# Output-side weights cast from DRAM to DRAM ahead of their use, instead of in the weight ring of the first output block

### Which function is being tuned?

```python
h = modulate(rmsnorm(x, norm_mix), sh_m, sc_m); hc = ...(ctx)      # x (4096, 1024) per core, ctx (256, 1024)
u, g, q, k, v, ga, gb = split(h @ w_in)
lru = bidirectional_rglru(dw_conv(u))           # two scans per channel group, gates by block-diagonal matmuls
ya = (lru * gelu(g)) @ w_out_lru                # 1280 x 1024
yb = block_attention(q, [k_ctx; k], [v_ctx; v]) @ w_out_attn    # 8 heads, 4096 queries, 4352 keys
x = x + g_m * ((sigmoid(ga) * ya + sigmoid(gb) * yb) @ w_out)
x = x + g_f * ((silu(hn @ w_gate) * (hn @ w_up)) @ w_ffn_out)   # hidden 2816; weights arrive in f32
```

### What was edited?

The casts leave the ring. A new `w_cast` issues, on GpSimd's queue, a casting DMA from the f32 weight in DRAM straight to the bf16 scratch in DRAM. Four tiles follow each of the recurrence's last 8 lines (32 tiles); the other 30 go one at every fourth item from the start of attention. A register made of the last operation issued (`lrun`) or of the exponential of an item (`xrun`) is given to each cast as something to wait for. All output blocks, block 0 too, load bf16 tiles from the scratch on SyncE's queue, each after its cast; the stores from the ring are gone.

```diff
+    lrun = Reg()
+    xrun = Reg()
+    wc = {"n": 0}
+
+    def w_cast(reads):
+        if wc["n"] < len(wtiles_of_block):
+            src, dst, n, reg = wtiles_of_block[wc["n"]]
+            S.add("pool", lambda e: e.dma_start(out=dst, in_=src), reads, [reg], dma=True, dur=n * 128 * 6 / 230e3, lat=2.2)
+            wc["n"] += 1
+
     gw_load(0)
...
             g_fill(m, 2 if d == 0 else 0)
             window(li)
             gw_load(li + 2)
+            if li >= 12:
+                for _ in range(4):
+                    w_cast([rXC[m][0], lrun])
+            lrun.w = S.ops[-1]
...
-    def w_store(upto):
-        while wst["stored"] < min(upto, NB):
-            k = wst["stored"]
-            src, dst, n, reg = wseq[k]
-            slot = wring[k % NW]
-            dma("sp", dst, slot.t[:, 0:n], reads=[slot.r], writes=[reg])
-            wst["stored"] += 1
-
     def w_issue():
...
-        if k < NB:
-            dma("pool", slot.t[:, 0:n], src, writes=[slot.r])
-            w_store(k - 2)
-        else:
-            w_store(NB)
-            dma("sp", slot.t[:, 0:n], dst, reads=[reg], writes=[slot.r])
+        dma("sp", slot.t[:, 0:n], dst, reads=[reg], writes=[slot.r])
         wst["issued"] += 1
...
         x_item(i)
+        if i % 4 == 0:
+            xrun.w = pts[i + 1].r.w
+            w_cast([xrun])
         state["i"] = i
```

### What does the profiler show before the change?

The page is one execution under the profiler, slowest core; times in us unless marked ns, Lnnn a source line. Parts: engine busy times, 40 slices in busy tenths (PEclk is TensorE's granted clock), DMA queues, the critical chain, the costliest instruction groups (busy, mean ns, idle before and its releaser), DMA issues.

```text
span 3922.9 us, 51792 instructions; the slowest of 8 cores (3898.7 to 3922.9 us)
## 1 busy us (share of the span) xinstructions
PE 3493.4 (89%) x15292; PEld 1468.3 (37%) x15292; DVE 2840.9 (72%) x3024; ACT 2215.4 (56%) x2499; POOL 782.3 (20%) x721
## 2 busy tenths in 40 slices
PE   5788877888889867789989999999999999999989
PEld 2343433332323322234433444443443444443434
DVE  1577776575665559988787788788788788788732
ACT  1444545888887657646545546546546546546410
POOL 1466763000000000050021030030040040040030
PEclk8898988988989889999999999999999999999999
DMA  8455535656666781177753352352352352352354
GB/s 211 125 170 163 161 123 151 149 135 150 146 144 170 209 215 31 26 165 176 157 162 108 102 166 90 106 171 83 106 171 85 104 175 79 112 172 74 110 182 139
DMA packets 298400, 537.06 MB, mean 137 GB/s; under 512 B 31120, under 2 KB 144016, under 8 KB 297872
## 3 DMA queue, kind: packets, MB, share of 16 engines
q1 hardware_dynamic: 262656, 459.94, 39.7%
q0 software_dynamic: 26256, 57.03, 8.9%
q10 hardware_dynamic: 9216, 16.78, 1.1%
HBM read 459.18 MB, written 114.56 MB: 146 GB/s over the span
## 4 chain that ended last, share of the span: by engine, by line
PE 70%; DVE 9%; ACT 8%; issue 7%; DMA 5%; POOL 1%; DVEq 0%; SPq 0%; ACTq 0%; POOLq 0%
PE psq L468 70%; DVE acc L474 5%; ACT tmp L459 2%; ACT pt L459 2%; ACT L459 1%; DMA rb<-RD 1%; DVE xo L482 1%; DMA x<-XC 1%; DMA wm<-w_mod 1%; ACT hT L459 1%; DVE xt L474 1%; ACT ab L459 1%; DVE tm L474 1%; DVE qa L482 0%; ACT gg L459 0%
## 5 line engine op out<-in xcount | busy, mean ns | idle before, releaser
L459 ACT ACTIVATE pt<-psq 128x1024 bf16<-128x1024 f32 x1088 | 1103.1, 1023 | 886.4 <-PE psq L468 796.8
L474 DVE TENSOR_TENSOR acc<-acc,pt 128x1024 f32<-128x1024 f32 x960 | 1227.8, 1279 | 256.3 <-ACT pt L459 212.4
L468 PE MATMUL psq<-mt,wr 128*128 128x512 bf16 x3328 | 813.0, 379 | 16.2 <-ACT mt L459 8.5
L468 PE MATMUL psq<-pt,Vt 128*128 128x512 bf16 x2176 | 654.8, 380 | 92.9 <-ACT pt L459 87.4
L468 PE MATMUL psq<-qh,KT 128*128 128x512 bf16 x2176 | 657.2, 380 | 30.6 <-DMA qh<-Q 30.6
L468 PE MATMUL psq<-hT,wt 128*128 128x512 bf16 x1664 | 429.3, 411 | 107.9 <-ACT gg L459 90.1
L468 PEld LDWEIGHTS psq<-mt,wr 128*128 128x128 bf16 x3328 | 319.8, 98 | 432.7 <-issue 66.9
L468 PEld LDWEIGHTS psq<-pt,Vt 128*128 128x128 bf16 x2176 | 195.4, 98 | 404.9 <-issue 216.0
L468 PE MATMUL psq<-aT,wr 128*128 128x512 bf16 x1408 | 332.0, 379 | 0.7 <-DVE ost L482 0.3
L468 PEld LDWEIGHTS psq<-qh,KT 128*128 128x128 bf16 x2176 | 212.7, 98 | 290.8 <-issue 35.9
L468 PE MATMUL psq<-xc,gw 128*128 128x512 bf16 (+3 forms) x936 | 282.2, 389 | 12.6 <-DMA xc<-XCB 10.4
(11 more groups left out here) (116 smaller groups left out, 3897.5 us busy)
## 6 DMA issues: line engine op xcount, KB each, us to landing
wr<-WFI SPq DMA_DIRECT2D x154, 512.0 KB, 3.8
x<-XC SPq DMA_DIRECT2D x80, 512.0 KB, 6.4
wr<-WFO SPq DMA_DIRECT2D x112, 352.0 KB, 3.1
xc<-XCB SPq DMA_DIRECT2D x144, 256.0 KB, 5.8
wm<-w_mod SPq DMA_DIRECT2D x20, 1024.0 KB, 6.3
XC<-xo SPq DMA_DIRECT2D x80, 228.0 KB, 2.4
wr<-WOL SPq DMA_DIRECT2D x56, 320.0 KB, 5.0
xt<-xT SPq DMA_DIRECT2D x8, 2048.0 KB, 11.7
```

What stands on the lines that cost most here:

```text
L459: return S.add("act", lambda e: e.activation(out=out, in_=in_, func=func, **kw), reads, writes, dur=0.11 + 0.000833 * fsz(out) + 0.09 * na ...
L468: return S.add("pe", lambda e: e.matmul(out, lhsT=lhsT, rhs=rhs, start=start, stop=stop), reads, writes, dur=d, lat=0.3)
L474: return S.add(eng, lambda e: e.tensor_tensor(out=out, in0=in0, in1=in1, op=op), reads, writes, dur=edur(eng, fsz(out), 1.13e-3))
```

### How long did it take before?

| | |
|---|---|
| time, median of 3 | 3946.91 us (3929.89 to 4344.06) |
| profiled execution | 3924.45 us, span 3922.9 us on core 7 (others 3898.7 to 3912.5) |
| PE / DVE / ACT / POOL busy | 89% / 72% / 56% / 20% of the span |
| chain that ended last | PE 70%, DVE 9%, ACT 8%, issue 7%, DMA 5% |
| DMA queue of GpSimd (q0) | 26256 packets, 57.03 MB, 8.9% of 16 engines' span |
| DMA queue of SyncE (q1) | 262656 packets, 459.94 MB, 39.7% |

### What did the forecast say?

Attention was taken as bound by PE where an output block runs inside an attention block, looser with output block 0. 20 - 2 - 12 gave some 6 us gained: 3939 us, range 3905 to 3982, within 2% at 0.92.

### What happened to the run time?

The kernel needs nearly the same time, 0.43% more.

| | before | after |
|---|---|---|
| time, median of 20 | 3945.62 us | 3964.98 us |
| after / before | | 1.0043, 95% interval 1.0022 to 1.0064 |
| profiled execution, slowest core's span | 3922.9 us | 3954.5 us |
| PE / DVE / ACT / POOL busy | 89 / 72 / 56 / 20% | 88 / 72 / 56 / 20% |
| end of the recurrence (start of the first KT load) | 1415.5 us | 1460.0 us |

The kernel became slower by 0.43%, about 17 us; this ratio compares fast runs alone, because in the others the cores of one die, or of both, ran at a lower granted clock. The last four rows are medians over the eight cores of one profiled execution of each kernel. KT are attention's keys. The rows are markers of where the time went: the recurrence gives away 44.5 us, the block with output block 0 returns 22, attention block 0 is unchanged.

A forecast was written before the change was run, and what follows sets the result against it.

The forecast's parts named there:

- the third term: Late recurrence: 32 casts delay loads of the convolved stream and gate weights queued behind them on GpSimd's queue; 12 us lost.
- The amount of traffic: Late recurrence: 32 casts write 11 MB, an estimated 70 us of all 16 DMA engines, at block 0's queue rate.
- its own rows: Profile rows of the late recurrence: DMA already at 0.75 to 0.85, PE and ACT not full.
- in the less loaded part: Late recurrence: cast groups, each waiting for the last of the group before, start as soon as line 12 ends.
- The gain at output block 0: Attention block carrying output block 0: 15 us between stretches plus a few us of looseness into the next block; about 20 gained.
- Attention block 0: First attention block: DVE busy 167.46 of 184 us, DMA at 0.09, so its 30 casts are nearly free; 2 us lost.
- The rival that was named: Recurrence and first attention block: DRAM-to-DRAM casts at half rate, 60 to 100 us lost, about 4020 us; slower by over 2%: 0.07.

### Why was the prediction wrong?

The forecast was 3939 us, some 6 us faster than before; measured was a ratio of 1.0043 (1.0022 to 1.0064), 3964.98 us, 17 us slower. The time lies inside the range of 3905 to 3982 us, but on the other side of the kernel before. The sum had three terms: 20 us gained in the attention block that carries output block 0, 2 us lost in attention block 0 to 30 of the casts, 12 us lost in the late recurrence to the other 32.

**Main cause of the outcome: the casts placed in the late recurrence delay its end by 44.5 us (1415.5 to 1460.0 us, median of eight cores), and the block with output block 0 gives back only 22.** The step that failed is the third term: 12 us were forecast. Some 30 of the 44.5 us are the casts' bytes, which make the recurrence's own loads land late; about 15 are the order of instructions and the places in the queues.

- The amount of traffic was forecast well: the 32 casts were to need some 70 us of all 16 DMA engines; in 1090 to 1300 us the GpSimd queue's share rose from 11.4 to 46.1%, which over 210 us is 73 us. What failed was the stretch that it was set against. The prediction put the 70 us into 350 us with 100 us idle, hence mostly hidden (its own rows, at shares of 0.75 to 0.85, leave 52 to 88). All casts went out between 1092 and 1273 us, and from 1090 to 1300 us the kernel before leaves only 33% of 210 us idle, 69 us. The share before and the casts' together come to about 1.0.
- What gave way were the recurrence's loads on SyncE's queue. A step's 512 KB f32 load, which has two buffers, landed after 14.2 us instead of 7.3, and VectorE waited 61.4 us for these loads in that stretch instead of 35.0; the chain that ended last holds four loads of 11 to 22 us. The prediction looked for the delay in loads that queue behind casts on GpSimd's queue; the four are not on that queue. With the casts moving a sixteenth of their bytes, in the same order of PE, DVE, ACT and GpSimd, the load landed after 7.0 us and the recurrence ended at 1430.1 us.
- The same bytes cost little when spread. With the same 32 casts issued one at a time over 16 lines, from 658 to 1267 us, the same 21.24 MB on that queue in the recurrence, the recurrence ended at 1424.0 us instead of 1460.0 and the kernel took 0.9946 (0.9925 to 0.9967) of the time before. The prediction saw that the groups wait only for each other and run early, "in the less loaded part", and counted that as good; it is what put all 32 into 181 us. Whether it is groups of four at once or simply so many bytes in so short a time stays open, and that kernel's order is another one too.
- About 15 of the 44.5 us did not go with the bytes: 1430.1 us with the casts shrunk, against 1415.5 before and 1420.0 with none. The marker scatters by some 7 us, but the whole times of the last two kernels of these differ as well: with shrunk casts 1.0043, with none 0.9982 of the kernel before. The scheduler in the program charges every cast to its one modelled DMA server and orders loads and engines anew. The prediction did not count that the order of every engine changes.
- It is not the long contiguous pieces of the casts: cut into 128 rows each, the f32 load landed after 15.2 us and the recurrence ended at 1449.7 us, inside the spread of the cores of the kernel after.

**The gain at output block 0 was sized right, with a doubtful reason.** 20 us were forecast, 15 from the difference of two stretches of 305 and 290 us and a few on top, because the ring would no longer wait for casts and stores; from the first to the second softmax reciprocal it was 313.8 us before and 291.8 after. The two intervals do not hold the same work: before, 1283 matmuls, after, 1234; the 49 others, by an estimate from these counts 11 us of PE, now fall to the next interval, which holds 1252 matmuls before and 1300 after and takes 293 us either way. So about half of the 22 us is work that found room there, the rest mostly less waiting. As for the reason: with all casts moved out of the ring into attention, nothing stored from it and only bf16 loaded, that block still took 317.9 us. With the same casts and the scheduler told that they are nearly free it took 300.3 us at nearly the same DMA share (0.61 and 0.63). So in that kernel most of the excess over 291.8 us, 17.6 of 26.1, is an order made for weights that the model holds late, not a wait in the ring. For the kernel before this is inferred: its waits of PE in that block name no weight load, but its own order was not run with cheap casts. How much of the last 8.5 us is traffic stays open.

**Attention block 0 was right.** 2 us were forecast for 30 casts there; from the first load of attention's keys to the first reciprocal it took 236.9 us before and 237.4 after, although the DMA share of a stretch of 150 us in it rose from 0.19 to 0.70. VectorE, busy 127.29 and 132.83 of these 150 us, sets its pace: its additions of softmax sums are 59% of the chain that ended last there, before and after.

The rival that was named, casts at half the rate and attention block 0 too short for its 30, did not happen: the rate was as forecast (73 us against 70) and that block kept its time.

### What carries over to other kernels?

Before traffic is moved into a stage, work out in which stretch it will really run, and set it against that stretch's idle time, not the whole stage's: here 73 us of the DMA engines' time fell into 210 us with 69 idle, where 350 us with 100 had been counted. Look also at how many buffers the stage's loads have and how long one may take to land; a mean share does not show it (0.78 cost little, 0.82 went with 30 us lost). A dependency that is meant to pace transfers should be on work of the stage; if it is the last operation that was issued, it may be one of the transfers, and they then wait only for each other and for their queue. Where a model inside the program orders the instructions, a new transfer also costs what the model believes of it, and an experiment that changes only the modelled duration shows how much.

### What did the runs show of the hardware?

A 512 KB load on SyncE's queue landed, in 1090 to 1300 us, after 7.3 us with 3.15 MB on GpSimd's queue (mean share of the DMA engines 0.67), after 6.9 us with 7.74 MB there, casts single (0.78), and after 14.2 us with 13.57 MB there, casts in groups of four (0.82). The engines' mean share does not tell these cases apart; whether the grouping or the other queue's bytes in the stretch do was not separated. Cutting each cast from 16 long pieces to 128 rows raised the queue's packets in that stretch from 2896 to 6336 and the mean share from 0.82 to 0.91, for 13.5 MB either way, and did not let the other queue's loads through sooner (15.2 us).
